# Fourteen weight pieces read back in bf16, and convolutions and tail in another order

**Trace summary.** The page is one execution under the profiler, slowest core; times in us unless marked ns, Lnnn a source line. Parts: engine busy times, 40 slices in busy tenths (PEclk is TensorE's granted clock), DMA queues, the critical chain, the costliest instruction groups (busy, mean ns, idle before and its releaser), DMA issues.

```text
span 783.2 us, 14342 instructions; the slowest of 8 cores (773.9 to 783.2 us)
## 1 busy us (share of the span) xinstructions
PE 695.5 (89%) x4080; PEld 325.8 (42%) x4080; DVE 440.6 (56%) x833; ACT 328.4 (42%) x585; POOL 63.1 (8%) x99
## 2 busy tenths in 40 slices
PE   1769999899988978999999859898999899999991
PEld 0224444344433433443444435444545345545450
DVE  0331346774576675384743416887467748853675
ACT  2612334444544312567633315435356523223463
POOL 2300000101010031000100000000101000000000
PEclk9989999999999999999999979999999999999996
DMA  8796943526272438474699973534514435641014
GB/s 204 145 218 121 195 84 54 84 53 108 38 112 45 82 54 163 90 179 68 114 177 226 255 181 69 147 60 87 95 28 81 72 76 105 118 83 29 1 55 191
DMA packets 32122, 85.06 MB, mean 109 GB/s; under 512 B 4768, under 2 KB 17568, under 8 KB 30368
## 3 DMA queue, kind: packets, MB, share of 16 engines
q0 software_dynamic: 13392, 45.85, 36.1%
q1 hardware_dynamic: 17792, 29.90, 13.8%
q10 hardware_dynamic: 864, 8.39, 3.0%
HBM read 107.50 MB, written 11.86 MB: 152 GB/s over the span
## 4 chain that ended last, share of the span: by engine, by line
PE 61%; DVE 13%; issue 9%; DMA 8%; ACT 4%; SPq 2%; DVEq 1%; ACTq 0%
PE bank L346 17%; PE bank L411 13%; PE bank L420 13%; PE bank L436 5%; DMA Z<-glu 4%; PE bank L426 3%; PE bank L371 3%; PE bank L355 3%; DMA Z<-glu_s 2%; DMA h<-xp 2%; DVE dt L772 2%; PE bank L399 2%; SPq L863 2%; DVE rows L624 2%; PE bank L448 1%
## 5 line engine op out<-in xcount | busy, mean ns | idle before, releaser
L346 PE MATMUL bank<-rows,wring 128*128 128x512 bf16 (+1 forms) x1280 | 251.3, 354 | 6.4 <-DVE dt L683 2.9
L346 PEld LDWEIGHTS bank<-rows,wring 128*128 128x128 bf16 x1280 | 115.3, 99 | 135.1 <-issue 22.4
L420 PE MATMUL bank<-rows,wring 128*128 128x512 bf16 (+1 forms) x640 | 130.4, 347 | 0.0
L411 PE MATMUL bank<-rows,wring 128*128 128x512 bf16 (+1 forms) x640 | 121.1, 350 | 3.1 <-DVE dt L683 2.6
L813 POOL DMA_DIRECT2D wring<-wts x82 | 43.6, 534 | 577.4 <-PE bank L346 327.4
L411 PEld LDWEIGHTS bank<-rows,wring 128*128 128x128 bf16 x640 | 57.3, 98 | 65.4 <-issue 8.0
L420 PEld LDWEIGHTS bank<-rows,wring 128*128 128x128 bf16 x640 | 57.8, 98 | 61.4
L724 DVE TENSOR_TENSOR h<-bank,h 128x512 f32<-128x512 f32 x80 | 46.6, 607 | 61.5 <-PE bank L411 57.2
L730 DVE SCALAR_TENSOR_TENSOR at<-at,bank 128x512 f32<-128x512 f32 x80 | 48.3, 604 | 46.5 <-ACT at L563 46.5
L558 ACT ACTIVATE rows<-h 128x512 bf16<-128x512 f32 x80 | 43.1, 562 | 74.3 <-DVE h L724 74.2
L436 PE MATMUL bank<-rows,wring 128*128 128x512 bf16 (+1 forms) x320 | 66.0, 352 | 9.1 <-DVE rows L624 9.1
(11 more groups left out here) (92 smaller groups left out, 556.5 us busy)
## 6 DMA issues: line engine op xcount, KB each, us to landing
wring<-wts POOLq DMA_DIRECT2D x82, 512.0 KB, 6.0
Z<-glu SPq DMA_DIRECT2D x64, 135.0 KB, 7.0
wide<-xp SPq DMA_DIRECT2D x2, 2048.0 KB, 11.8
y_p<-h ACTq DMA_DIRECT2D x4, 1024.0 KB, 8.0
h<-xp ACTq DMA_DIRECT2D x2, 2048.0 KB, 11.4
y_p<-h SPq DMA_DIRECT2D x4, 1024.0 KB, 4.1
Z<-glu_s SPq DMA_DIRECT2D x16, 151.5 KB, 10.0
h<-xp SPq DMA_DIRECT2D x4, 512.0 KB, 14.4
```

Source lines behind the costliest of these rows:

```text
L346: mm = pe.matmul(b[:, 0:T(t)], lhsT=wt(t, chunk, k), rhs=src[:, k, 0:T(t)], start=(k == 0), stop=(k == 7))
L411: mm = pe.matmul(b[:, 0:T(t)], lhsT=wt(t, chunk, k), rhs=yc(t)[:, k, 0:T(t)], start=(k == 0), stop=(k == 7))
L420: mm = pe.matmul(b[:, 0:T(t)], lhsT=wt(t, (f"gate{l}", oc), k), rhs=hb(t)[:, k, 0:T(t)], start=(k == 0), stop=(k == 7))
```

**Timings so far.**

| what | us |
|---|---|
| median of 3 executions (783.91 to 786.5) | 784.82 |
| the profiled execution | 784.74 |
| span of its slowest core (the others 773.9 to 781.0) | 783.2 |
| TensorE matmuls busy, 4080 of them | 695.5 |
| VectorE busy | 440.6 |
| ScalarE busy | 328.4 |
| `Z<-glu` copies, 64, median from issue to landing | 7.0 |
| `Z<-glu_s` copies, 16 | 10.0 |
| `wring<-wts` pieces, 82 of 512 KB written | 6.0 |

**Computes.**

```python
hn = rmsnorm(h, g0); a_bg, a_cg, a_x, a_z, b_val, b_gate, b_z = split(hn @ w_in_even)     # 1024 -> 7 x 512
y_a = a_bg * causal_dwconv(a_cg * a_x, width=3) * silu(a_z)
conv_b = causal_dwconv(b_val * sigmoid(b_gate), width=31) + bias
y_b = silu(layernorm(conv_b)) * silu(b_z)
h = h + concat(y_a, y_b) @ w_out_even
h = h + (p @ ple_proj) * sigmoid(h @ ple_gate)
# layer 1: hn @ w_in_odd -> u, z; multiscale pooling of u, group maps, * silu(z), @ w_out_odd, the same gate
y = rmsnorm(h, final_norm_g)                                                         # and the new states
```

**Patch.** The first 14 pieces are written from the ring to a DRAM scratch in bf16 during phase one, when tile 1 first uses them, and phase two reads them from there. A ring buffer is refilled only when its write-back has landed. The prompt convolutions stand one step nearer to the `glu` row they read, the later tiles follow 5 steps behind instead of 4, and the sample tile has a `Z` buffer of its own. The sample tile moves to the leading group for layer 1's output and gates, so that tile 3 alone comes last, stored in four quarters. Activation tables are loaded only where the set changes, `glu_s` is doubled on ScalarE instead of GpSimd, the first loads are reordered, and the stores and reads of the tiles move.

```diff
+KEPT = 14
...
     if t == S:
-        steps = [[item for item in step if not item[0].startswith(("ln", "yb"))] for step in even_steps(0)]
-        steps = [[(item[0], S, item[2]) for item in step] for step in steps]
-        for i, items in ((27, [("lnsum", S)]), (28, [("lnvar", S), ("lnroot", S)]), (29, [("lnx", S, 0), ("lnx", S, 1), ("yb", S, 0)]),
-                         (30, [("yb", S, 1), ("lnx", S, 2), ("lnx", S, 3), ("yb", S, 2)]), (31, [("yb", S, 3)])):
-            steps[i] += items
-        return steps
-    return [[("v", t, 0)], [("g", t, 0), ("shift", t, 0)], [("z", t, 0)], [("v", t, 1)], [("g", t, 1), ("shift", t, 1)], [("z", t, 1)],
-            [("conv", t, 0)], [("v", t, 2), ("cast", t, 0)], [("g", t, 2), ("shift", t, 2)], [("z", t, 2)],
-            [("conv", t, 1)], [("v", t, 3), ("cast", t, 1)], [("g", t, 3), ("shift", t, 3)], [("z", t, 3)],
-            [("conv", t, 2)], [("cg", t, 0), ("cast", t, 2)], [("ax", t, 0)], [("bg", t, 0)], [("conv", t, 3)], [("az", t, 0), ("cast", t, 3)],
-            [("cg", t, 1), ("ya", t, 0)], [("ax", t, 1), ("lnsum", t)], [("bg", t, 1), ("lnvar", t)], [("az", t, 1), ("lnroot", t)],
-            [("cg", t, 2), ("ya", t, 1), ("lnx", t, 0)], [("ax", t, 2), ("lnx", t, 1), ("yb", t, 0)], [("bg", t, 2), ("lnx", t, 2), ("yb", t, 1)],
-            [("az", t, 2), ("lnx", t, 3), ("yb", t, 2)], [("cg", t, 3), ("ya", t, 2), ("yb", t, 3)], [("ax", t, 3)], [("bg", t, 3)], [("az", t, 3), ("ya", t, 3)]]
+        return [[("v", t, 0)], [("g", t, 0), ("shift", t, 0)], [("z", t, 0)], [("v", t, 1)], [("g", t, 1), ("shift", t, 1)], [("conv", t, 0)],
+                [("z", t, 1), ("cast", t, 0)], [("v", t, 2)], [("g", t, 2), ("shift", t, 2)], [("conv", t, 1)], [("z", t, 2), ("cast", t, 1)],
+                [("v", t, 3)], [("g", t, 3), ("shift", t, 3)], [("conv", t, 2)], [("z", t, 3), ("cast", t, 2)], [("cg", t, 0)], [("conv", t, 3)],
+                [("ax", t, 0)], [("bg", t, 0)], [("az", t, 0), ("cast", t, 3)], [("cg", t, 1), ("ya", t, 0)], [("ax", t, 1)], [("bg", t, 1)], [("az", t, 1)],
+                [("cg", t, 2), ("ya", t, 1)], [("ax", t, 2)], [("bg", t, 2)], [("az", t, 2), ("lnsum", t)], [("cg", t, 3), ("ya", t, 2), ("lnvar", t), ("lnroot", t)],
+                [("ax", t, 3), ("lnx", t, 0), ("lnx", t, 1), ("yb", t, 0)], [("bg", t, 3), ("yb", t, 1), ("lnx", t, 2), ("lnx", t, 3), ("yb", t, 2)],
+                [("az", t, 3), ("ya", t, 3), ("yb", t, 3)]]
+    first = [[("conv", t, 0)], [("z", t, 1), ("cast", t, 0)]]
+    if t == 0:
+        first = [[("z", t, 1)], [("conv", t, 0), ("cast", t, 0)]]
+    return [[("v", t, 0)], [("g", t, 0), ("shift", t, 0)], [("z", t, 0)], [("v", t, 1)], [("g", t, 1), ("shift", t, 1)]] + first + [
+            [("v", t, 2)], [("g", t, 2), ("shift", t, 2)], [("conv", t, 1)], [("z", t, 2), ("cast", t, 1)],
+            [("v", t, 3)], [("g", t, 3), ("shift", t, 3)], [("conv", t, 2)], [("z", t, 3), ("cast", t, 2)],
+            [("cg", t, 0)], [("ax", t, 0)], [("conv", t, 3)], [("bg", t, 0), ("cast", t, 3)], [("az", t, 0)],
+            [("cg", t, 1), ("ya", t, 0)], [("ax", t, 1), ("lnsum", t)], [("bg", t, 1), ("lnvar", t)], [("az", t, 1), ("lnroot", t)]] + tail
...
-    o = [("square", 0, 0, k) for k in range(8)] + sums(0, 0, range(8)) + [("root", ((0, 0),))]
+    o = [("table",)] + [("square", 0, 0, k) for k in range(8)] + sums(0, 0, range(8)) + [("root", ((0, 0),))]
...
         if ph == 0:
-            extra = spread("square", 1, 0, range(0, 2), 4) + [(2, sums(1, 0, range(8)) + [("root", ((1, 0),))])] + spread("scale", 1, 0, [3], 8) + [(8, [("inputs",)])]
+            extra = spread("square", 1, 0, range(1, 3), 4) + [(3, sums(1, 0, range(8)) + [("root", ((1, 0),))])] + spread("scale", 1, 0, [4], 8) + [(8, [("inputs",)])]
         else:
-            extra = ([(i, [("scale", 3, 0, 2 * i + 2), ("scale", 3, 0, 2 * i + 3)]) for i in range(3)] + [(0, [("square", 1, 2, 7)]), (2, sums(1, 2, range(4, 8)) + [("root", ((1, 2),))])]
-                     + spread("scale", 0, 2, (3, 5, 7, 9)) + [(6, [("store", 0, 0)]), (10, [("store", 0, 1)]), (16, [("again", 2)])]
-                     + spread("scale", 1, 2, (11, 13, 15, 17)) + [(14, [("store", 1, 0)]), (18, [("store", 1, 1)]), (24, [("again", 3)])])
-        o += staggered(both([even_steps(u) for u in lead]), [even_steps(u) for u in more], 4, extra)
-        o += staggered([[("out", u, 0, k) for u in lead] for k in range(8)], [[[("out", u, 0, k)] for k in range(8)] for u in more], 8)
-        o += gates(lead, more, 0, [e for u in lead for e in spread("scale", u, 1, (11, 12, 13, 14))])
+            extra = ([(i, [("scale", 3, 0, 2 * i), ("scale", 3, 0, 2 * i + 1)]) for i in range(4)] + [(0, [("square", 1, 2, 7)]), (2, sums(1, 2, range(4, 8)) + [("root", ((1, 2),))])]
+                     + [(0, [("store", 0, 0)])] + spread("scale", 0, 2, (4, 5, 6, 7), 1, 4) + [(8, [("store", 0, 1)]), (16, [("again", 2, 0)]), (20, [("again", 2, 1)])]
+                     + spread("scale", 1, 2, (9, 11, 13, 15)) + [(12, [("store", 1, 0)]), (17, [("store", 1, 1)]), (24, [("again", 3, 0)]), (28, [("again", 3, 1)])])
+        o += staggered(even_steps(a), [even_steps(u) for u in more], 5, extra)
+        o += staggered([[("out", a, 0, k)] for k in range(8)], [[[("out", u, 0, k)] for k in range(8)] for u in more], 8,
+                       [(2 * j, [("twice", j)]) for j in range(4)] if ph == 0 else ())
...
+        lead, more = [a] + [S] * ph, [b]
...
-            o += gates(lead, more, 1, [e for u in lead for e in spread("scale", u, 2, (11, 12, 13, 14))] + [(13, [("store", a, 0)]), (15, [("store", a, 1)])]
-                       + [(15, [("store", S, 0)]) for u in lead if u == S])
-    o += [("square", u, 2, 7) for u in more] + sums(3, 2, range(4, 8)) + (sums(S, 2, range(8)) if S in more else []) + [("root", tuple((u, 2) for u in more))]
+            o += gates(lead, more, 1, [e for u in lead for e in spread("scale", u, 2, (11, 12, 13, 14))] + [(13, [("store", a, 0)]), (15, [("store", a, 1), ("store", S, 0)])])
+    o += [("table",), ("square", 3, 2, 7)] + sums(3, 2, range(4, 8)) + [("root", ((3, 2),))]
     for k in range(8):
-        o += [("scale", 3, 2, k)] + ([("store", 3, k // 4)] if k % 4 == 3 else [])
-    if S in more:
-        o += [("scale", S, 2, k) for k in range(8)] + [("store", S, 0)]
+        o += [("scale", 3, 2, k)] + ([("last", k // 2)] if k % 2 else [])
...
+    wscr = nc.dram_tensor("wscr", [KEPT, 128, 2048], BF16).ap()
...
-    glu = [sb(f"glu{i}", [128, 544], BF16) for i in range(6)]; glu_last = sb("glu_last", [128, 4, 30], BF16); glu_s = sb("glu_s", [128, 4, 612], BF16)
-    Z = [sb(f"Z{i}", [128, 4, 608], BF16) for i in range(3)]
+    glu = [sb(f"glu{i}", [128, 544], BF16) for i in range(5)]; glu_last = sb("glu_last", [128, 4, 30], BF16); glu_s = sb("glu_s", [128, 4, 612], BF16)
+    Z = [sb(f"Z{i}", [128, 4, 544 if i < 3 else 608], BF16) for i in range(4)]
...
+        def table(name=LOGEXP):
+
+            if loaded[0] != name:
+                act.preload_act_table_set(name)
+                loaded[0] = name
...
+        def twice(j):
+            if j == 0:
+                act.wait_ge(*past("stb", 0))
+            act.activation(out=glu_s[:, j, :], in_=glu_s[:, j, :], func=AF.Copy, scale=2.0).then_inc(*up("twice", j))
...
-            if t == 3:
-                act.wait_ge(*past("onbs", 0))
+            if t in (2, 3):
+                act.wait_ge(*past("onbs" if t == 3 else "onb", 0))
...
+            kept = piece[0] == 1 and piece[1] < KEPT
+            if kept:
+                pool.wait_ge(*past(f"wb{SLOT[0, piece[1]]}", (0, piece[1])))
+            pool.dma_start(out=wring[SLOT[piece]][:], in_=wscr[piece[1]] if kept else wts[piece[1]]).then_inc(*up(f"w{SLOT[piece]}", piece, 16))
...
         weights(LARGE[0])
-        weights(LARGE[1])
         pool.wait_ge(*past("par", 0))
         pool.tensor_tensor(out=wconv[:].rearrange("p j m q c -> p (j m q) c"), in0=csts[:, 0:32].unsqueeze(1).broadcast_to([128, 128, 32]),
-                           in1=wcvs[:].unsqueeze(2).broadcast_to([128, 128, 32]), op=ALU.mult).then_inc(*up("wconv", 0))
+                           in1=wcvs.unsqueeze(2).broadcast_to([128, 128, 32]), op=ALU.mult).then_inc(*up("wconv", 0))
+        pool.wait_ge(*past("x03", 0))
+        weights(LARGE[1])
+        weights(LARGE[2])
         pool.wait_ge(*past("x1", 1))
-        for piece in LARGE[2:NSLOT - 1] + SMALL[:1]:
+        for piece in LARGE[3:NSLOT - 1] + SMALL[:1]:
...
+                if piece[0] == 0 and piece[1] < KEPT:
+                    pool.wait_ge(*past(f"wb{SLOT[piece]}", piece))
                 weights(AFTER[piece])
...
-            i, before = shifted.take((t, j), ("pconv", (t, j)))
+            if t < S:
+                i, before = shifted.take((t, j), ("pconv", (t, j)))
+            else:
+                i, before = 3, ("pconv", (S, j - 1)) if j else None
...
+        def last(q):
+            sp.wait_ge(*past("hn", (3, 2, 2 * q + 1)))
```

(111 more changed lines are left out.)

**Forecast.** TensorE was taken to bound the kernel where uninterrupted, with waits for shifted copies interrupting it. Gains of 7, 2, 2, up to 1 and 1 us, less 1 us of cost, made about -12 us: 773 us, between 763 and 785.

**Outcome.** The kernel now needs 0.64% less time.

The changed kernel takes 780.26 us (777.62 to 782.0, 6 executions) where the kernel before took 785.03 us in the same comparison: a ratio of 0.9936, 95% interval 0.992 to 0.9952.

The account below looks back on a forecast made before the run.

Parts of the forecast that it names:

- no wait to lengthen: About 45 to 150 us: fourteen write-backs add 27 us of DMA time, share 0.79 rises to about 1, TensorE unharmed.
- nearer convolutions and write-backs: Cost term of the sum: convolutions a step closer to their copies and the added write-backs together lose 1 us.
- the doubling taken off GpSimd: Gain term of the sum: taking this work off GpSimd gives up to 1 us.
- The rival named in the prediction: Copies wait 2 to 4 us longer behind 512 KB SyncE writes; eight stall TensorE, slow its clock: 792 us; slower, chance 0.11.
- The phase two term: Around 420 to 460 us: 7 us of the 10.0 us sample wait and 2 us of slow clock go.
- The start: Kernel start: one weight piece, 3.2 us, stands ahead of x instead of two, worth 2 us.
- The wait for copies there: Near the start: the first prompt tiles' wait for shifted copies stays, as write-backs join there.
- The tail: Kernel end: the sample's scalings and store no longer come last, worth 1 us net.

**Why the prediction was right in its direction and wrong in its size.**

The forecast was 773 us, 12 us faster, between 763 and 785; the kernel took 780.26 us, 4.8 us faster (0.9936 of the time before, 0.992 to 0.9952). The time lies in the range, but the gain is less than half of the one forecast.

**The main cause of the missing gain: one moved load.** The change loads the samples' convolution state (612 KB as bf16, cast on GpSimd's queue) at tile 1's first convolution, at 68.4 us, where the kernel before loaded it at 226.8 us. It falls on shifted copies issued at 67.2 to 69.1 us. Those took 18.4 us to land, 19.0 at most, and the convolution wanted the last of them after 12.3 us; TensorE stood 6.83 us in the slowest core (5.6 us in the mean of the eight), and the 32 matmuls behind the wait took 3.26 us where as many took 1.91 just before. From the first convolution to layer 0's output phase one took 113.2 us instead of 106.4 (mean of the cores). With this load alone put at 114.3 us, and all else as changed, that stage took 106.7 us and the kernel 770.7 to 772.2 us, a ratio of 0.9846 (0.9817 to 0.9875). That is the forecast time, but partly by luck: several terms of the sum were wrong both ways, as below.

**The load needed company.** Moving it is enough to win the time back, but it did not make the copies late alone. The change also issues the three sample inputs (512, 320 and 704 KB) at 64.5 to 65.6 us, just ahead of these copies, where the kernel before issued them at 74.7 us, behind them, and its copies landed in 3.2 to 5.2 us. With the state load later the copies still took 10.1 to 14.1 us (medians of the eight cores), and with the inputs later too 5.5 to 7.9. And the nearer convolution takes slack away: with the convolutions a step farther the last copy had 15.7 us instead of 12.3, so by an estimate from these rows 3.4 us of the 6.83 us wait are nearness. Whether moving the inputs alone would have been enough was not run.

**The step that failed** was that 60 to 100 us had "no wait to lengthen". A stretch with no wait is not one with slack: the sum asked neither how far the copies' landing stood from their use nor what else the diff puts there. It counted the added write-backs as the only new traffic, put nearer convolutions and write-backs at 1 us together, where the stage lost 6.8, and had no term for the state load, which it read as part of "the doubling taken off GpSimd", or for the sample inputs. The DMA share could not have told: it was 0.81 with the long wait and no write-backs, and 1.00 with all write-backs, both loads later and no wait (at 60 to 100 us, slowest cores).

**The write-backs are harmless, as forecast.** With no piece written or read back that stage took 113.1 us, with pieces only written 112.5, with one written and fourteen bf16 reads 112.3. They raise the DMA share at 60 to 100 us (0.81 without any, 1.03 with them, in the slowest cores) and cost at most about 1 us. The rival named in the prediction, copies late behind writes on SyncE's queue, is wrong in its cause; a late copy that stalls TensorE and pulls its clock down is what happened, once in phase one and for another reason.

**Nearness in phase two.** With the prompt convolutions put a step farther again the way to layer 0's output in phase two took 138.7 us, with near ones and the pieces in bf16 142.1 to 143.8 us. The first convolution there waits 4.0 to 7.0 us for its copies on the cores of the changed kernel (mean 5.5, no such wait before), 0.2 to 4.5 us with the farther order (mean 1.8). Over the whole kernel less is left: against the kernel with near convolutions and the state load later, the farther order gained 3.6 us there and 1.3 in the same stage of phase one, but its later stages (layer 1 in phase one, the way to phase two, the end) were 3.0 us longer together, and the mean span of the cores was 763.5 us against 765.5. In the slowest core's time the two are not told apart (762.4 to 770.3 us, a ratio of 0.9783, 0.9707 to 0.9858, against 0.9846, 0.9817 to 0.9875).

**The phase two term named a wait that went, but bf16 reads are not what took most of it.** The prediction had bf16 reads free the DMA engines where the sample tile waits 10.0 us for its copies, named the sample's own buffer besides, and took 7 us of wait and 2 of slow clock off. The wait did fall, to 0.8 us, but it falls without bf16 too: from 8.1 us in the mean of the cores to 1.7 with all weights in float32 and 1.1 with the pieces only written back, and to 0.3 with the change. So most of it belongs to the rest of the change (the sample's own buffer, the moved stores and reads, the order), which the runs do not take apart. The bf16 reads are worth 4.0 us in that stage (147.8 against 143.8), and without them the whole change is a small loss, 1.0029 (1.0007 to 1.0052). The stage gained 5.3 us instead of 9, as the new wait at the phase's first convolution stands against the one that went; that the copies before it would stand nearer their use was not followed through.

**The small terms.** The start was put at 2 us and gave 3.7 (first projection at 21.0 instead of 24.7 us, mean of the cores), 3.4 of them to the first convolution. The wait for copies there was said to stay and did not (5.1 to 0.4 us in the slowest cores), yet the way from the first projection to the first convolution is no shorter (27.9 and 28.2 us). The doubling on GpSimd was put at up to 1 us; the stage around it, from layer 0's to layer 1's output in phase one, gained 4.8 us, and the trace of before shows most of them. Its timelines of VectorE and GpSimd:

```profile
275.82 6.41 POOL L829 TENSOR_SCALAR glu_s<-glu_s 128x2448 bf16<-128x2448 bf16 x1
...
278.35 3.92 DVE L754 COPY tails<-wide 128x16 f32<-128x16 f32 x1 [1.21 <-ACT wide L576]
```

VectorE's copy of 16 columns took 3.92 us while GpSimd worked, and ended with it; the same copy takes 0.17 us elsewhere in that trace. TensorE waited 4.0 us behind it, and 0.5 us at the same place after the change. All this is the same on all eight cores, so by the traces 3.5 of the 4.8 us go back to it; no run put the doubling back alone. The tail was put at 1 us gained; from phase two's layer 0 output to the end all changed kernels take 254.9 to 255.9 us, the kernel before 253.0. Of the 1.9 us lost with the change (mean of the cores), 1.9 come before layer 1's first projection (79.2 us for 77.3), ahead of where the sample tile changed its place; there TensorE waits 2.9 to 3.0 us for VectorE in layer 0's output matmuls, on every core, instead of 1.7. The way on to layer 1's output gained 0.4, and the last part, where the sample tile now stands elsewhere, lost 0.5. What makes that wait longer is open.

**What to carry to other kernels.**

Before adding or moving a transfer, list every transfer that the diff issues in the crowded stretch, not the ones it is named for, and compare for the transfers already there the time from issue to landing with the time from issue to first use, of the last one; here 19.0 us met 12.3 us. "The engine never waits here" bounds nothing: a copy that lands before its use shows no wait, however little time is left over, until one more load stands beside it. The DMA share does not show it either: a share of 1.00 went with no wait at all. A load with no consumer for 100 us belongs behind the crowd, and one such move (45 us later) was worth 8 us (773.5 to 765.5 us, mean span of the cores). And run a change's parts apart before one of them is credited: here the wait that bf16 reads were to remove was mostly gone without them.

**What the runs showed of the hardware that was not expected.**

Two transfers of about the same size were not alike to the copies beside them. Fourteen write-backs of 512 KB on SyncE's own queue, the one that the copies use, left phase one's stage from first convolution to layer 0's output where it was (112.5 against 113.1 us), while one load of 612 KB on GpSimd's queue cost 6.5 us of it (113.2 against 106.7), with three loads ahead of it on SyncE's queue. The Trainium skill, in "DMA: Bandwidth & Descriptors", section "Queues, rings and completion order", says that each DMA engine takes the queues in turn, a whole packet at a time. That the two queues share the engines agrees with these runs (the copies took 18.4 us with the load beside them, 14.1 without); why the write-backs are so much cheaper is left open, and no run here shows single packets.

A GpSimd instruction of 6.41 us held a VectorE copy of 16 float32 columns for 3.92 us. The Trainium skill's "GPSIMD Engine Reference", section "Specifications", says that GpSimd's SBUF interfaces are shared with VectorE, with contention for some of VectorE's instructions. The trace agrees: 3.92 us against 0.17, on all eight cores, while two products of VectorE that began at 275.74 us, with one operand from PSUM and under the same GpSimd instruction, took 1.41 us together, as they do without it.

A wait of 6.83 us cost more than itself: the granted clock of 60 to 100 us fell from 1.00 to 0.91, and 32 matmuls took 3.26 us instead of 1.91; at the lower of the clock's two levels, 1.2 GHz, they would take twice 1.91, so most of them ran there.
